# Two key and value buffers for all sixteen sample units, and an earlier w_out load, in a decoder step

## The chip, the cores and the metric

The kernel runs on one core of a Trainium2 chip. The metric is the device time of one execution in microseconds (us), as the median of the runs. A difference of up to about 0.2%, 3 us here, can't be told from no change.

## What is computed

One decoder layer is applied to a prompt (256 tokens) and to eight samples of 8 new tokens, each of which has 1,024 past positions in a paged cache. All data is float32.

```
proj = x @ w_in                       # q, k, v of stick-breaking and of differential heads
sb_out = stick_breaking_attention(sb_q, [cache_sb_k, sb_k], [cache_sb_v, sb_v])
d_out  = differential_attention(d_q, [cache_diff_k, d_k], [cache_diff_v, d_v], lam, slopes)
x = layer_norm(alpha * x + concat(sb_out, rms_norm(d_out)) @ w_out)
logits = x @ w_router + b_router      # top 4 of 32 experts for each token
ffn = sum over chosen experts: gate * (swiglu(x @ w_gate_up[e] + b) @ w_down[e] + b_down[e])
y = layer_norm(alpha * x + ffn)
```

## The kernel before

The program has three blocks, with a barrier of all engines between them. The first projects x, attends for the samples and then for the prompt. The second projects with w_out, norms and routes. The third runs the experts: it streams 12 MB of weights for each of 32 experts through a ring.

**The ring.** `slot[0]` to `slot[11]` hold 1 MB each (128 partitions of 8 KB). In the expert block, slots 0 to 7 take `w_gate_up` and 8 to 11 take `w_down`. In the first block the same slots are the buffers of the samples: `K_raw[0]` is slots 0 and 1, `V_raw[0]` 2 and 3, `K_raw[1]` 4 and 5, `V_raw[1]` 6 and 7, `K_raw[2]` 8 and 9, `V_raw[2]` 10 and 11. Slots 8 to 11 first serve the projection (`w_half`, `sample_rows`, `upper`, `key_rows`), and at the end of the block they take `w_out`, 1 MB each.

**The units.** The sample attention is cut into 16 units: unit u is one sample of one head group, 0 to 7 stick-breaking, 8 to 15 differential. A unit needs 2 MB of past keys (one indirect DMA, L239) and 2 MB of past values (four indirect DMAs, L246), both issued by POOL. `buf(u)` says which buffer a unit uses: `u % 2` for units below `THIRD` = 10, and from there on 2, 0, 1, 2, 0, 1.

**The order of POOL.** After a start, iteration u issues `keys(u + 3)` and then `values(u + 1)`. `keys` waits on `keys_turned` until the unit that had this buffer before was transposed by DVE (L1117, two transposes for each half of a unit's keys). `values` waits on `mixed` until the matmuls of the unit that had this buffer before are through (L702 for past values, L708 for the unit's own rows, whose last one raises `mixed`). The first unit in buffer 2 waits for neither; it waits for the projection to be done with slots 8 to 11.

**The order of the consumers.** In iteration u, DVE transposes half 0 of unit u + 1 (`turn_keys`), works on unit u and transposes half 1 of unit u + 1. PE, in iteration u, scores, mixes unit u - 1 in three pieces (`mix_values`), of which the first waits for all four value transfers of the unit (`values_loaded`), and the last ends with `mixed`. After the sixteenth unit, PE turns its rows (L716) and scores the first prompt heads (L762), which ACT waits for (L1031).

**The order of SP.** For each unit, SP copies the unit's own 8 value rows (`load_own`, L335) once its buffer is free. After the last, it loads `w_out` (L391) and eight of the twelve slots of expert 0 (L259), two at a time, each pair behind a wait for the slots it overwrites. SP's transfers go through queue q1, POOL's through queue q0; both are served by the same 16 DMA engines.

Of the kernel before, what the change touches and what calls it, by code (L numbers as in the profile page):

```python
# [21 lines left out]
PROMPT, DEC_B, DEC_T = 256, 8, 8  # L22
# [124 lines left out]
def decoder_step(nc, a, out, consts, scratch):  # L147
# [5 lines left out]
    with ExitStack() as ctx:  # L153
# [5 lines left out]
        def sem(name):  # L159
            return ctx.enter_context(nc.semaphore(name))  # L160
# [36 lines left out]
        side_done, side_copied = ([sem(f"side_done{b}") for b in SIDES], [sem(f"side_copied{b}") for b in SIDES])  # L197
        upper_copied = sem("upper_copied")
        key_rows_out, sample_keys_out, values_out = sem("key_rows_out"), sem("sample_keys_out"), sem("values_out")
# [19 lines left out]
        page_i = small_i[0:DEC_B, 208:216]  # L219
        UNITS = [(y, b) for y in range(2) for b in range(DEC_B)]  # L220
        N_UNITS = len(UNITS)
        THIRD = DEC_B + 2

        def buf(u):

            return u % 2 if u < THIRD else (u - THIRD + 2) % 3

# [4 lines left out]
        def before_in_buffer(u):  # L232

            return max((v for v in range(u) if buf(v) == buf(u)), default=None)
# [15 lines left out]
        def load_weights(sp, e, s):  # L250

            if s < KD:
                src = a["w_gate_up"][0, bass.ds(e, 1), s * P:(s + 1) * P, :].rearrange("e p n -> (e p) n")
                dst = slot[s]
            else:
                j = s - KD
                src = a["w_down"][0, bass.ds(e, 1), 2 * j * P:(2 * j + 2) * P, :].rearrange("e (r p) n -> p (e r) n", p=P)
                dst = slot[s].rearrange("p (r n) -> p r n", r=2)
            sp.dma_start(dst, src).then_inc(w_loaded[s], 16)  # L259
# [6 lines left out]
        def nth(y, use):  # L266

            order = FIRST_SIDE if use in FIRST_SIDE else SECOND_SIDE
            side = y if use in FIRST_SIDE else 1 - y
            earlier = (len(SECOND_SIDE) if use in FIRST_SIDE else len(FIRST_SIDE)) * y  # L270
            return side, earlier + order.index(use) + 1
# [30 lines left out]
        keys_turned, blocks_ready, scored, z_used = sem("keys_turned"), sem("blocks_ready"), sem("scored"), sem("z_used")  # L302
# [6 lines left out]
        mixed, o_copied, o_turned, mix_stored = sem("mixed"), sem("o_copied"), sem("o_turned"), sem("mix_stored")  # L309
# [19 lines left out]
        with nc.Block() as block:  # L329
            @block.sync  # L330
            def _(sp):
                def load_own(u):

                    y, b = UNITS[u]
                    sp.dma_start(v_own[buf(u)][0:DEC_T, :], v_new[8 * b:8 * b + 8, 2, y * 512:(y + 1) * 512]  # L335
                                 ).then_inc(own_loaded[buf(u)], 16)

                def half_used(i):

                    n, second = divmod(i, 2)  # L340
                    y, kind = divmod(n, 3)
                    if kind == 0 or second:
                        side, count = nth(y, ("sample_q", "keys1", "values1")[kind])
                        sp.wait_ge(side_done[side], count)
                    else:
                        sp.wait_ge(w_half_used, 2 * y + kind)

                def load_halves(first, end):

                    for i in range(first, end):  # L350
                        if i >= 3:
                            half_used(i - 3)
                        n, second = divmod(i, 2)
                        sp.dma_start(w_half[i % 3], w_in[512 * second:512 * second + 512, n * 512:(n + 1) * 512].rearrange(
                            "(k p) n -> p k n", p=P)).then_inc(w_half_loaded[i % 3], 16)

                def rows_out(y, use):

                    side, count = nth(y, use)
                    sp.wait_ge(side_copied[side], count)  # L360
                    if use == "sample_k":
                        sp.dma_start(out[(NAMES[3 * y + 1], 2)], sample_rows[64:128, :]).then_inc(sample_keys_out, 16)
                    elif use == "sample_v":
                        sp.dma_start(out[(NAMES[3 * y + 2], 2)], v_new[0:64, 2, y * 512:(y + 1) * 512]
                                     ).then_inc(values_out, 16)
                    elif use in ("keys0", "keys1"):
                        sp.dma_start(out[(NAMES[3 * y + 1], int(use[-1]))], key_rows).then_inc(key_rows_out, 16)
                    else:
                        sp.dma_start(out[(NAMES[3 * y + 2], int(use[-1]))],
                                     v_new[:, int(use[-1]), y * 512:(y + 1) * 512]).then_inc(values_out, 16)  # L370

                sp.dma_start(page_i, a["page_table"]).then_inc(table_loaded, 16)
                sp.dma_start(ident, consts[:, 0:P]).then_inc(ident_loaded, 16)
                for b in (2, 0, 1):
                    sp.dma_start(x_in[0:BLOCKS[b][1], b, :], x_dram[b]).then_inc(x_loaded[b], 16)
                sp.dma_start(pick_run, consts[0:DEC_B + 1, CONST_W:]).then_inc(pick_loaded, 16)
                load_halves(0, 3)
                sp.dma_start(tab[:, P:], consts[:, P:CONST_W]).then_inc(tab_loaded, 16)
                for i, n in enumerate(("lambda_q1", "lambda_k1", "lambda_q2", "lambda_k2")):
                    sp.dma_start(lam_in[:, i * HD:(i + 1) * HD], a[n].to_broadcast([P, HD])).then_inc(lam_loaded, 16)  # L380
                load_halves(3, 5)
                rows_out(0, "keys0")
                rows_out(0, "sample_k")
                load_halves(5, 7)
                rows_out(0, "keys1")
                rows_out(0, "sample_v")
                load_own(0)
                load_own(1)

                def load_w_out(j):  # L390
                    sp.dma_start(slot[8 + j].rearrange("p (r n) -> p r n", r=2),  # L391
                                 a["w_out"][0, 2 * j * P:(2 * j + 2) * P, :].rearrange("(r p) n -> p r n", p=P)
                                 ).then_inc(w_out_loaded, 16)

                for u in range(2, N_UNITS):
                    if u == 2:
                        rows_out(0, "values0")
                        load_halves(7, 9)
                        rows_out(0, "values1")
                    if u == 4:  # L400
                        load_halves(9, 11)
                    if u == 5:
                        rows_out(1, "keys0")
                    if u == 6:
                        load_halves(11, 12)
                        rows_out(1, "sample_k")
                        rows_out(1, "keys1")
                    if u == 7:
                        rows_out(1, "sample_v")
                        rows_out(1, "values0")  # L410
                    if u == 8:
                        rows_out(1, "values1")
                    v = before_in_buffer(u)
                    if v is not None:
                        sp.wait_ge(mixed, v + 1)
                    load_own(u)

                sp.wait_ge(keys_turned, 2 * (N_UNITS - 2))
                load_w_out(0)
                load_w_out(1)  # L420
                sp.wait_ge(keys_turned, 2 * (N_UNITS - 1))
                load_weights(sp, 0, 0)
                load_weights(sp, 0, 1)
                sp.wait_ge(mixed, N_UNITS - 2)
                load_w_out(2)
                load_w_out(3)
                sp.wait_ge(keys_turned, 2 * N_UNITS)
                load_weights(sp, 0, 4)
                load_weights(sp, 0, 5)
                sp.wait_ge(mixed, N_UNITS - 1)  # L430
                load_weights(sp, 0, 2)
                load_weights(sp, 0, 3)
                sp.wait_ge(mixed, N_UNITS)
                load_weights(sp, 0, 6)
                load_weights(sp, 0, 7)
                sp.wait_ge(key_rows_out, 4 * 16)
                sp.wait_ge(sample_keys_out, 2 * 16)
                sp.wait_ge(values_out, 6 * 16)
# [1622 lines left out]
```

## Time and profile before

| | |
|---|---|
| median of 3 runs | 1475.11 us (1474.9 to 1475.49) |
| the profiled execution | 1477.24 us |
| its span, first to last instruction | 1474.9 us |
| PE busy | 1311.1 us (89%) |
| DVE busy | 470.6 us (32%) |
| mean granted TensorE clock | 0.907 |
| moved by DMA | 508.03 MB, 344 GB/s in the mean |

The busy shares are means over stages with different limits: the sample units run from about 35 to 320 us, the prompt attention to 381, the second block to about 440, and the experts fill the rest. A stage has to be read by itself.

### The profile page before, as it was taken

The numbers are of one execution on the slowest core, as the hardware profiler recorded it, in microseconds if no ns is written. First come the engines' busy times: TensorE is split into PE (matmuls) and PEld (weight loads), VectorE is DVE, ScalarE is ACT, GpSimd is POOL, SyncE is SP. The second block draws the span as 40 slices with busy tenths as digits, with TensorE's granted clock in tenths as the row PEclk, the third lists the DMA queues.
The fourth block names the chain that finished last, engine by engine and source line by source line (L and its number), as shares of the span: only waits on it lengthen the run. The fifth ranks groups of instructions, "written<-read, shape, count | busy, mean of one in ns | idle before, by whom it ended". The sixth has DMA issues, their size and how long they took to land.

```text
span 1474.9 us, 19251 instructions
## 1 busy us (share of the span) xinstructions
PE 1311.1 (89%) x7180; PEld 504.8 (34%) x7181; DVE 470.6 (32%) x806; ACT 207.4 (14%) x495; POOL 123.0 (8%) x155
## 2 busy tenths in 40 slices
PE   8799998866888999899989999899989999989993
PEld 6346444434453222232323222232223222223221
DVE  1144354536454222222222222222222322222225
ACT  1143343335311000000000000000000000000001
POOL 2003134300001000000000000000000000000000
PEclk9989997765877999999999999999999989999997
DMA  9538689780235999999999999799999999999991
GB/s 355 212 130 332 246 332 397 290 364 1 97 150 212 412 416 417 418 417 417 416 418 417 417 417 416 280 399 417 417 418 417 416 365 414 417 419 417 416 412 39
DMA packets 99939, 508.03 MB, mean 344 GB/s; under 512 B 10893, under 2 KB 11021, under 8 KB 65082
## 3 DMA queue, kind: packets, MB, share of 16 engines
q1 hardware_dynamic: 85522, 431.14, 72.4%
q0 software_dynamic: 14240, 76.03, 13.2%
q8 instruction: 29, 0.48, 0.1%
q10 hardware_dynamic: 136, 0.28, 0.1%
q14 instruction: 12, 0.10, 0.0%
HBM read 501.91 MB, written 5.24 MB: 344 GB/s over the span
## 4 chain that ended last, share of the span: by engine, by line
PE 56%; DVE 7%; DMA 2%; SPq 1%; ACT 1%; issue 1%; ACTq 0%; DVEq 0%; POOLq 0%; POOL 0%
PE psum L1802 30%; PE psum L1832 18%; PE psum L1772 6%; DMA arena<-in_w_gate_up 2%; DVE arena L1956 2%; DVE arena L1960 2%; PE psum L1822 2%; DVE arena L1952 2%; SPq L259 1%; ACT arena L1886 1%; DVE arena L1953 1%; PE psum L1853 0%; DVE arena L2013 0%; DVE arena L2010 0%; DVE arena L1923 0%
## 5 line engine op out<-in xcount | busy, mean ns | idle before, releaser
L1802 PE MATMUL psum<-arena 128*64 128x512 f32 x2112 | 476.7, 598 | 3.3 <-issue 2.2
L1923 DVE SCALAR_TENSOR_TENSOR arena<-psum,arena 128x1024 f32<-128x1024 f32 (+2 forms) x132 | 128.1, 1010 | 591.8 <-PE psum L1772 591.4
L1832 PE MATMUL psum<-arena 128*64 128x512 f32 x1056 | 275.0, 681 | 22.7 <-ACT arena L1886 22.7
L1802 PEld LDWEIGHTS psum<-arena 128*64 128x64 f32 x2112 | 146.1, 137 | 323.0 <-issue 315.4
L1832 PEld LDWEIGHTS psum<-arena 128*64 128x64 f32 x1056 | 82.4, 155 | 194.6 <-issue 163.5
L1772 PE MATMUL psum<-arena 64*128 64x512 f32 (+1 forms) x396 | 107.5, 632 | 0.9 <-ACT arena L1890 0.9
L1884 ACT ACTIVATE arena<-arena 128x512 f32<-128x512 f32 x33 | 20.8, 632 | 577.7 <-DVE arena L1952 577.7
L1743 POOL COPY small_i<-small_i 128x1 int32 (+1 forms) x34 | 6.2, 183 | 1045.8 <-PE psum L1764 887.7
L1117 DVE STREAM_TRANSPOSE arena<-arena 128x1024 f32<-128x1024 f32 x64 | 74.9, 1215 | 0.3 <-DVE arena L1144 0.2
L548 PE MATMUL psum<-arena 128*128 128x512 f32 x128 | 66.7, 656 | 9.1 <-DMA arena<-in_w_in 5.5
L1952 DVE TENSOR_SCALAR arena<-psum 128x512 f32<-128x512 f32 x33 | 22.9, 693 | 135.3 <-PE psum L1802 135.3
L1781 PE MATMUL psum<-arena 1*64 1x512 f32 x272 | 37.0, 612 | 29.2 <-DVE arena L1953 28.3
L1890 ACT ACTIVATE arena<-psum 128x512 f32<-128x512 f32 x33 | 19.8, 600 | 280.9 <-PE psum L1832 280.9
L1772 PEld LDWEIGHTS psum<-arena 64*128 64x128 f32 (+1 forms) x396 | 26.5, 167 | 79.3 <-issue 79.3
L637 PE MATMUL psum<-arena 128*32 128x264 f32 x512 | 46.4, 492 | 3.1 <-issue 2.3
L702 PE MATMUL psum<-arena 128*16 128x128 f32 x1024 | 42.4, 302 | 4.6 <-DVEq L1219 4.5
L1746 POOL DMA_INDIRECT arena<-x_rows,small_i x34 | 40.1, 1179 | 26.8 <-POOL small_i L1743 26.8
L548 PEld LDWEIGHTS psum<-arena 128*128 128x128 f32 x128 | 24.3, 206 | 34.8 <-issue 23.6
L536 PE MATMUL psum<-arena 128*128 128x256 f32 x128 | 32.6, 412 | 0.8 <-ACT arena L817 0.8
L246 POOL DMA_INDIRECT arena<-in_cache_diff_v,small_i x32 | 30.0, 939 | 38.7 <-PE psum L708 31.1
L1822 PE MATMUL psum<-arena 128*128 128x128 f32 x132 | 22.7, 297 | 9.7 <-DVE arena L1960 9.7
L246 POOL DMA_INDIRECT arena<-in_cache_sb_v,small_i x32 | 30.1, 940 | 11.6 <-issue 7.9
(235 smaller groups left out, 932.6 us busy)
## 6 DMA issues: line engine op xcount, KB each, us to landing
arena<-in_w_gate_up SPq DMA_DIRECT2D x256, 1024.0 KB, 15.8
arena<-in_w_down SPq DMA_DIRECT2D x128, 1024.0 KB, 14.3
arena<-in_w_in SPq DMA_DIRECT2D x12, 1024.0 KB, 7.9
arena<-in_w_out SPq DMA_DIRECT2D x4, 1024.0 KB, 10.4
out<-arena SPq DMA_DIRECT2D x12, 256.0 KB, 2.3
arena<-in_x_prompt SPq DMA_DIRECT2D x4, 512.0 KB, 5.0
arena<-in_b_gate_up ACTq DMA_DIRECT2D x68, 4.0 KB
arena<-in_ln_g SPq DMA_DIRECT2D x2, 512.0 KB, 6.5
```

Source lines behind the costliest of these rows:

```text
L246: pool.indirect_dma_start(V_raw[buf(u)][:, j * 1024:(j + 1) * 1024], None, value_runs[y], bass.IndirectOffsetOnAxis(ap=value_run[:, j, b:b ...
L548: ins = nc.tensor.matmul(psum[:, bank, :], xT[:, k, b * P:(b + 1) * P], w, start=(k == 0), stop=(k == KD - 1))
L637: ins = nc.tensor.matmul(z_of(u, h)[32 * g:32 * g + 32, :], q_blocks[u % 2][:, j, :], T[:, j, :], start=(y == 0 and d == 0), stop=(y == 1 ...
L702: nc.tensor.matmul(psum[32 * g:32 * g + 16, O_BANK, 0:P], w_past[n][:, r:r + 16], V_raw[buf(u)][:, pg * 512 + g * P:pg * 512 + (g + 1) * P ...
L1117: ins = nc.vector.transpose(turned[:, :, :, d, :], raw[:, :, :, 2 * h + d, :])
L1746: pool.indirect_dma_start(xg, None, x1_dram, bass.IndirectOffsetOnAxis(ap=idx_now, axis=0)).then_inc(gathered, 16)
L1772: ins = nc.tensor.matmul(psum[0:nt, banks[h], :], scatter[r, t0:t0 + nt], y_rows[r, :], start=True, stop=True)
L1802: ins = nc.tensor.matmul(psum[64 * h:64 * h + 64, n, :], x_k, slot[k][:, col:col + 512], start=False, stop=(k == KD - 1))
L1822: ins = nc.tensor.transpose(psum[:, 3, c * P:(c + 1) * P], hid[:, c * P:(c + 1) * P], ident)
L1832: ins = nc.tensor.matmul(psum[64 * h:64 * h + 64, 4, :], h_k, slot[s][:, col:col + 512], start=(k == 0), stop=(k == KD - 1))
L1923: ins = nc.vector.scalar_tensor_tensor(out=r, in0=psum[0:nt, banks[h]:banks[h] + at_once, :], scalar=item_gate[0:nt, b, col], in1=r, op0=A ...
L1952: nc.vector.tensor_scalar(gate_in, psum[:, 0, :], LIMIT, None, ALU.min).then_inc(gate_clamped, 1)
```

## The change

`THIRD` becomes 16, so `buf(u)` is `u % 2` for every unit and no unit uses slots 8 to 11. These are free from the end of the projection on. SP loads `w_out` into them inside its loop over units: one transfer of 1 MB each ahead of `load_own` of units 11, 12, 13 and 14; the first has the waits that `values` had for the third buffer. The two pairs of `w_out` transfers behind the loop are gone. The waits of the expert weights are unchanged.

```
-        THIRD = DEC_B + 2
+        THIRD = N_UNITS
...
                     if u == 8:
                         rows_out(1, "values1")
+                    if u == 11:
+                        side, count = nth(1, "values1")
+                        sp.wait_ge(side_done[side], count)
+                        side, count = nth(1, "sample_v")
+                        sp.wait_ge(side_copied[side], count)
+                        sp.wait_ge(key_rows_out, 4 * 16)
+                        sp.wait_ge(sample_keys_out, 2 * 16)
+                    if u in (11, 12, 13, 14):
+                        load_w_out(u - 11)
                     v = before_in_buffer(u)
                     if v is not None:
                         sp.wait_ge(mixed, v + 1)
                     load_own(u)
 
-                sp.wait_ge(keys_turned, 2 * (N_UNITS - 2))
-                load_w_out(0)
-                load_w_out(1)
                 sp.wait_ge(keys_turned, 2 * (N_UNITS - 1))
                 load_weights(sp, 0, 0)
                 load_weights(sp, 0, 1)
-                sp.wait_ge(mixed, N_UNITS - 2)
-                load_w_out(2)
-                load_w_out(3)
                 sp.wait_ge(keys_turned, 2 * N_UNITS)
```

On SP, from the own rows of unit 9 on, the kernel before has these rows. L335 is a unit's own rows, `in_w_out` and `in_w_gate_up` name what is loaded, and a wait stands behind the transfer that it holds.

```order
L335 DMA arena<-arena 8x512 [waits mixed] x2
L335 DMA arena<-arena 8x512
L335 DMA arena<-arena 8x512 [waits mixed] x5
L391 DMA arena<-in_w_out 128x2x1024 [waits keys_turned]
L391 DMA arena<-in_w_out 128x2x1024
L259 DMA arena<-in_w_gate_up 128x2048 [waits keys_turned]
L259 DMA arena<-in_w_gate_up 128x2048
L391 DMA arena<-in_w_out 128x2x1024 [waits mixed]
L391 DMA arena<-in_w_out 128x2x1024
L259 DMA arena<-in_w_gate_up 128x2048 [waits keys_turned]
```

The changed kernel has these rows at the same place.

```order
L335 DMA arena<-arena 8x512 [waits mixed] x3
L391 DMA arena<-in_w_out 128x2x1024 [waits key_rows_out,sample_keys_out,side_copied7,side_done7]
L335 DMA arena<-arena 8x512 [waits mixed]
L391 DMA arena<-in_w_out 128x2x1024
L335 DMA arena<-arena 8x512 [waits mixed]
L391 DMA arena<-in_w_out 128x2x1024
L335 DMA arena<-arena 8x512 [waits mixed]
L391 DMA arena<-in_w_out 128x2x1024
L335 DMA arena<-arena 8x512 [waits mixed] x2
L259 DMA arena<-in_w_gate_up 128x2048 [waits keys_turned]
L259 DMA arena<-in_w_gate_up 128x2048
L259 DMA arena<-in_w_gate_up 128x2048 [waits keys_turned]
```

The four `w_out` rows moved up between the own rows of the last units, and the first four weight rows now stand together behind the own rows of units 14 and 15.

On POOL, before, these are the keys of unit 10, the values of 8, the keys of 11, the values of 9, the keys of 12 and the values of 10.

```order
L239 DMA arena<-in_cache_diff_k,small_i 128x4096 [waits side_done7]
L246 DMA arena<-in_cache_diff_v,small_i 128x1024 [waits mixed]
L246 DMA arena<-in_cache_diff_v,small_i 128x1024 x3
L239 DMA arena<-in_cache_diff_k,small_i 128x4096 [waits keys_turned]
L246 DMA arena<-in_cache_diff_v,small_i 128x1024 [waits mixed]
L246 DMA arena<-in_cache_diff_v,small_i 128x1024 x3
L239 DMA arena<-in_cache_diff_k,small_i 128x4096 [waits keys_turned]
L246 DMA arena<-in_cache_diff_v,small_i 128x1024 [waits key_rows_out,sample_keys_out,side_copied7,side_done7]
```

The changed kernel has the same transfers in the same order, with these waits.

```order
L239 DMA arena<-in_cache_diff_k,small_i 128x4096 [waits keys_turned]
L246 DMA arena<-in_cache_diff_v,small_i 128x1024 [waits mixed]
L246 DMA arena<-in_cache_diff_v,small_i 128x1024 x3
L239 DMA arena<-in_cache_diff_k,small_i 128x4096 [waits keys_turned]
L246 DMA arena<-in_cache_diff_v,small_i 128x1024 [waits mixed]
L246 DMA arena<-in_cache_diff_v,small_i 128x1024 x3
L239 DMA arena<-in_cache_diff_k,small_i 128x4096 [waits keys_turned]
L246 DMA arena<-in_cache_diff_v,small_i 128x1024 [waits mixed]
```

No row moved on POOL. The keys of unit 10 and the values of unit 10 now wait for a unit before them, and in every later row the value waited for is that of two units back where it was three.

## Rows read from the trace of the kernel before

**Rows 1.** Stages: busy us of each engine (instructions), PE clock, DMA share, GB/s
```profile
core 0: us, PE busy (x) PEld busy (x) DVE busy (x) ACT busy (x) POOL busy (x), PEclk, DMA share, GB/s
215.00:275.00 60.00, 50.45 (x570) 26.12 (x568) 30.73 (x56) 23.28 (x88) 25.93 (x28) 0.77 1.00 400
276.00:290.00 14.00, 12.37 (x134) 6.12 (x133) 7.18 (x16) 5.05 (x19) 4.17 (x5) 0.74 0.50 160
...
329.00:380.00 51.00, 28.45 (x140) 20.96 (x140) 33.65 (x65) 26.38 (x54) 0.00 (x0) 0.55 0.00 0
450.00:1450.00 1000.00, 932.94 (x4114) 294.12 (x4115) 256.36 (x371) 64.46 (x105) 46.30 (x68) 0.95 0.98 400
```

**Rows 2.** Timeline of PE: start, duration, instructions, idle before and its releaser
```profile
275.90 0.62 PE L708 MATMUL psum<-arena 8*16 8x128 f32 x8
...
295.12 0.63 PE L702 MATMUL psum<-arena 128*16 128x128 f32 x16 [0.55 <-DVEq L1219]
...
301.08 0.62 PE L708 MATMUL psum<-arena 8*16 8x128 f32 x8
...
306.11 1.06 PE L702 MATMUL psum<-arena 128*16 128x128 f32 x16
...
315.81 3.62 PE L702 MATMUL psum<-arena 128*16 128x128 f32 x64 [0.66 <-DVEq L1219]
319.36 0.62 PE L708 MATMUL psum<-arena 8*16 8x128 f32 x8
...
320.73 2.06 PE L762 MATMUL psum<-arena 64*128 64x128 f32 x32
```

**Rows 3.** Timeline of POOL: issues of keys and values, units 14, 12, 15, 13, 14, 15
```profile
248.96 0.94 POOL L239 DMA_INDIRECT arena<-in_cache_diff_k,small_i  x1 [5.17 <-DVE arena L1117]
...
251.94 0.94 POOL L246 DMA_INDIRECT arena<-in_cache_diff_v,small_i  x1 [2.04 <-PE psum L708]
...
260.49 0.94 POOL L239 DMA_INDIRECT arena<-in_cache_diff_k,small_i  x1 [3.89 <-DVE arena L1117]
264.33 0.94 POOL L246 DMA_INDIRECT arena<-in_cache_diff_v,small_i  x1 [2.90 <-PE psum L708]
...
276.83 0.94 POOL L246 DMA_INDIRECT arena<-in_cache_diff_v,small_i  x1 [7.82 <-PE psum L708]
...
289.58 0.94 POOL L246 DMA_INDIRECT arena<-in_cache_diff_v,small_i  x1 [8.09 <-PE psum L708]
```

**Rows 4.** Landing of the five key transfers issued from 215 to 262 us
```profile
DMA to landing us min/median/max: 10.3/12.2/14.2
```

**Rows 5.** Landing of the four value transfers issued from 276 to 281 us
```profile
DMA to landing us min/median/max: 3.9/5.8/6.0
```

**Rows 6.** Timeline of DVE: the transposes that free and that need keys
```profile
270.92 2.35 DVE L1117 STREAM_TRANSPOSE arena<-arena 128x1024 f32<-128x1024 f32 x2
...
289.93 2.37 DVE L1117 STREAM_TRANSPOSE arena<-arena 128x1024 f32<-128x1024 f32 x2
```

**Rows 7.** DMA queues from 294 to 301 us: packets, MB, share of 16 engines
```profile
q1 hardware_dynamic: 398, 1.56, 54.6%
q0 software_dynamic: 377, 1.37, 48.4%
```

**Rows 8.** DMA queues from 301 to 304 us
```profile
q1 hardware_dynamic: 106, 0.84, 67.5%
q0 software_dynamic: 103, 0.40, 33.1%
```

**Rows 9.** DMA queue of POOL from 292 to 293 us
```profile
q0 software_dynamic: 15, 0.06, 14.9%
```

**Rows 10.** Timeline of SP: the issues behind its loop over units
```profile
290.01 0.95 SPq L391 DMA_DIRECT2D arena<-in_w_out  x2
291.01 0.97 SPq L259 DMA_DIRECT2D arena<-in_w_gate_up  x2
301.77 0.89 SPq L391 DMA_DIRECT2D arena<-in_w_out  x2
302.70 12.35 SPq L259 DMA_DIRECT2D arena<-in_w_gate_up  x4
```

**Rows 11.** Timeline of ACT: the first prompt activation
```profile
321.94 1.03 ACT L1031 ACTIVATE arena<-psum 128x1024 f32<-128x1024 f32 x1 [1.52 <-PE psum L762]
```

## The prediction

> **What bounds the kernel now.** I read the busy time by stage first, since the change touches only the last six sample units and what stands behind them. [rows 1] shows four stages. From 215 to 275 us, the units with three buffers, the DMA engines are busy all the time (share 1.00, 400 GB/s), yet from 276 to 290 us, in units of the same kind, the share is 0.50. So DMA does not bound the units: POOL runs ahead of them as far as the buffers allow, and then stops. From 329 to 380 us, the prompt attention, the DMA engines do nothing. From 450 us on, the experts run at a share of 0.98: that stage is a stream of weights, and it starts when routing is done. A delay anywhere on the chain of sample units, prompt and routing therefore moves the end by its full size, and a transfer that comes early into the ring gains nothing as long as it is there by then.
>
> Next the timeline of PE, which sets the pace of the units. The sample units end one after another with L708, at 276.5, 301.7 and 320.0 us for units 11, 13 and 15 [rows 2]; two units take 25.2 us, so one takes 12.6 us. No row of this stretch names a transfer as what PE, ACT or DVE waited for. After unit 15 there is no cover left: PE scores the first prompt heads at 320.73 us, and ACT's first prompt activation waited for just that [rows 2, 11]. So the mix of unit 15, which begins at 315.81 us, is on the path.
>
> **What the early w_out is worth: nothing.** PE reads w_out in the second block, after 381 us. Before, it was issued at 290.01 and 301.77 us [rows 10], and the stage from 329 us on has no transfer in flight [rows 1], so it had been there for 50 us. No term of the sum comes from it. Its cost is its place among the other transfers.
>
> **What the missing third buffer costs in units 10 to 14.** Each unit's loads are issued one unit later. The values of unit 13 went out at 264.33 us, when unit 10 was mixed; now they wait for unit 11, mixed at 276.52 us, which is when unit 14's went out before (276.83) [rows 2, 3]. They are needed by L702 at 295.12 us [rows 2]: 18.3 us from issue to need. The keys of unit 15 went out at 260.49 us; now they wait for the second half of unit 13, transposed at 270.92 + 2.35 = 273.27 us, and DVE needs them at 289.93 us [rows 6]: 16.6 us. The landings to set beside these: 14.2 us was the longest of keys behind a full queue [rows 4], so 2.4 us remain before anything is added.
>
> What is added is w_out, 1.05 MB beside each unit's 4.19 MB. At the 419 GB/s that the queues of rows 7 move (2.93 MB in 7 us) a key or value load takes 5.0 us and a w_out transfer 2.5 us, 12.5 us for a unit that takes 12.6. I follow the queue of POOL, served in order. Keys of 14 end at about 269, values of 12 at 276, keys of 15 run from 276 to 282 and land at about 283.5, 6.5 us ahead of need; values of 13 end at 288.5 and land at about 290, 5 us ahead. The step from end to landing, 1.7 us, is chosen so that this bookkeeping gives the landings of before. By the mean of 400 GB/s [rows 1] a unit's 5.24 MB take 13.1 us and the queue falls back by 0.5 us a unit, 2 us over four, still inside the 5 us. So I cost these units at nothing, and what hides the loads is the work of one unit, 12.6 us. If that cover failed, PE would wait for what is missing in each unit.
>
> **What it costs in unit 15.** Here is the term. The values of unit 15 were issued at 289.58 us [rows 3]. Now they wait for unit 13, mixed at 301.08 + 0.62 = 301.70 us [rows 2], so POOL issues them at about 302.0. Need is at 315.81, which leaves 13.8 us. Alone they would make it: from issue of the first to landing of the last it took 3.75 + 5.9 = 9.7 us in an idle queue [rows 5]. They are not alone. SP's own wait for unit 13 (own rows of unit 15) ends at the same 301.70, and behind it stand four weight transfers whose slots are all free by then, 4.2 MB. In the kernel before SP also issued at this time, but the values had been on their way since 292.
>
> How two full queues share is what the per-queue rows show. From 294 to 301 us, w_out and values: 1.56 against 1.37 MB, 398 against 377 packets [rows 7]. From 301 to 304 us, gate_up weights and values: 0.84 against 0.40 MB, but 106 against 103 packets [rows 8]. The turn goes by packets, and the packets of w_gate_up (rows of 8 KB) carry twice those of the values (rows of 4 KB). So values beside these weights get 0.40 / 3 = 0.133 MB/us, about 0.14 for full seconds without the edges. The Trainium skill (DMA: Bandwidth & Descriptors, section on queues, rings and completion order) says that each engine takes turns between the queues at packet granularity; by that rule, the trace agrees (106 against 103). The same page (SWDGE vs HWDGE vs iDMA) gives a packet as preferably at most 4096 B, by which both queues would get the same bytes; the trace shows 7.9 KB a packet on q1, so the measurement decides, and the equal split is the first rival below.
>
> The sum. First packets come 1.9 to 3.1 us after POOL's first issue (the upper end is 289.58 to about 292.7, since only 15 packets were seen until 293 [rows 9]): 303.9 to 305.1. Then 2.10 MB at 0.133 to 0.14 MB/us, 15.0 to 15.8 us, as the 4.2 MB on the other side last just as long (0.84 / 3 = 0.28 MB/us, 15 us) and two more weights are issued when unit 14 is mixed. Landing is 1.0 to 1.7 us after. That is 319.9 to 322.6 us against a need at 315.81: late by 4.1 to 6.8 us, and I take 5.4. PE's first piece of unit 15 waits for all four transfers; behind it on PE stand the rest of unit 15, its rows, and the prompt scores, for which ACT waits, and so everything.
>
> **The clock behind the stall.** The mix of unit 15 runs at the 1.2 GHz level now (0.62 us for L708, as at 276), the scores behind it at 2.4 GHz. With PE idle for 5 us ahead of it, either may change. At the high level the 64 matmuls take about 64 x 0.63 / 16 = 2.5 us, not 3.6, a gain of 1.3 with L708 [rows 2]; at the low one the scores take at most twice 2.06, a loss of 2.1. I take zero and put both in the range. The Trainium skill (TensorE: Matmul & The Clock Gate, section on what is actually happening) has idle time lead to the low level, which by it makes the loss the likelier of the two.
>
> In total: 1477.24 + 5.4 = 1482.6 for the profiled execution, whose time lies 2.1 us above the median of the runs, so 1480.5 us for the median.
>
> **The rivals.**
> - *The queues split bytes, not packets.* For it: w_out and values did [rows 7]; against it: [rows 8], if only over 3 us. Values at 0.209 MB/us take 10.0 us, end at 314.5, land at 315.9: late by 0.1 to 1, and 1475.6 us. This is the case on the other side, no change. It decides where the rate passes 2.10 / 13.1 = 0.16 MB/us, at which the delay falls under 3 us. Chance 0.12, with anything else that brings the values in time.
> - *Units 11 to 14 stall too*, since w_out takes the last 0.1 us of each unit's DMA time. For it: the share of 1.00 [rows 1]; against it: the 5 us in hand, from the sums above. It needs over 1.2 us lost in each of four units; at twice that, the values of unit 13 or the keys of unit 15 come 3 to 5 us late, and the total is about 1484.5. Chance 0.07.
> - *Faster*, with the values in time and the clock at the higher level from there on: 1.3 us from the mix, 2 more from prompt matmuls that run at the low level now. 1472 us. Nothing speaks for it but that the clock depends on when work falls. Chance 0.03.
> - The forecast, late values in unit 15 alone: 0.78.
>
> **How the numbers follow.** A delay of 4.1 to 6.8 with the clock's -1.3 to +2.1 gives 1477.9 to 1484.0; I widen it below by 0.6 to 1477.3, for a share of the queues that is less uneven than in those 3 us, and to 1484.5 above for the second rival. Within 0.2% is what a measurement can't tell from no change. The forecast's own low tail reaches under 3 us in about one case in twenty; with it, same is 0.16, faster 0.03, slower 0.81.
>
> **What the profile would show.** Right: PE's times the same as before up to 315.8 us; POOL's keys and values of units 11 to 15 issued one unit later; the queue of POOL at about a third of the bytes from 304 to 319 us; the mix of unit 15 starting at about 321 us, with a transfer as the releaser; and the same shift at the start of the experts. Wrong: the mix starting by 317 us; a wait for a transfer in units 11 to 14; or a shift that the prompt attention or routing gives back, which would mean that something there waits for a thing other than the sample units.

## The result

| | median | against before, 95% interval |
|---|---|---|
| before | 1475.06 us (12 runs) | |
| changed | 1481.33 us (12 runs) | 1.0042 [1.0027, 1.0056] |
| changed, again beside other kernels | 1479.54 us (7 runs) | 1.0033 [1.0021, 1.0045] |

In microseconds the ratios are +6.2 [4.0, 8.3] and +4.9 [3.1, 6.6]. The forecast was 1480.5, range 1477.3 to 1484.5. The span of the profiled execution went from 1474.9 to 1478.9 us, 4.0 us and so less than the medians say. The main reason lies ahead of the change: this execution was already 2.5 us early when the keys of unit 9 were issued (194.94 us, before 197.42), in a part that the change doesn't touch. So I compare the two traces from a common point behind that, the end of unit 13 (L708 before, L711 now; three lines were added above it).

The timeline of PE in the changed kernel answers to [rows 2].

```profile
273.32 0.62 PE L711 MATMUL psum<-arena 8*16 8x128 f32 x8
...
292.39 0.63 PE L705 MATMUL psum<-arena 128*16 128x128 f32 x16 [0.55 <-DVEq L1222]
...
298.42 0.62 PE L711 MATMUL psum<-arena 8*16 8x128 f32 x8
...
310.90 0.62 PE L711 MATMUL psum<-arena 8*16 8x128 f32 x8
...
318.33 3.61 PE L705 MATMUL psum<-arena 128*16 128x128 f32 x64 [5.84 <-DMA arena<-in_cache_diff_v,small_i]
321.87 0.62 PE L711 MATMUL psum<-arena 8*16 8x128 f32 x8
...
323.39 3.79 PE L765 MATMUL psum<-arena 64*128 64x128 f32 x32
```

The mix of unit 15 is the only row of the sample units that waits for a transfer. Unit 13 ends at 299.04 us and the mix starts at 318.33, 19.29 us later; before it was 315.81 - 301.70 = 14.11. The stall is 5.2 us; the other 0.66 us of the 5.84 were there before, with another releaser. Behind it stands a second difference: the prompt scores take 3.79 us where they took 2.06.

The timeline of ACT in the changed kernel, first prompt activation, answers to [rows 11].

```profile
325.52 1.02 ACT L1034 ACTIVATE arena<-psum 128x1024 f32<-128x1024 f32 x1 [2.59 <-PE psum L765]
```

From the start of the mix to this activation it is 7.19 us now and was 6.13. From the end of unit 13 it is 26.48 us and was 20.24: 6.24 us later, of which 5.18 are the wait and 1.06 the slower clock. The whole of it reaches the second block: from this activation to PE's first matmul there it is 59.14 us in both traces.

Not all of it reaches the experts in this profile. These are PE's first 16 matmuls with `w_out` and the first matmuls of the experts, two lines of before and two of the changed kernel.

```profile
381.08 5.35 PE L1430 MATMUL psum<-arena 128*64 128x512 f32 x16 [1.05 <-PEq L329]
...
458.77 13.95 PE L1802 MATMUL psum<-arena 128*64 128x512 f32 x64 [0.41 <-issue]
...
384.66 3.65 PE L1433 MATMUL psum<-arena 128*64 128x512 f32 x16 [1.05 <-PEq L329]
...
461.51 13.85 PE L1805 MATMUL psum<-arena 128*64 128x512 f32 x50
```

From the end of unit 13 to the first matmul of the experts it is 157.07 us before and 162.47 now, 5.4 us more and not 6.2. The 16 matmuls with `w_out` took 1.7 us less here, at a granted clock of 1.00 where it was 0.68 before; 0.9 us of that was lost again by the first matmul of the experts. In the second profile of the changed kernel these 16 matmuls took 5.35 us as before, and the experts began 6.3 us late.

The issues of POOL answer to [rows 3] (keys of 15, values of 13, 14 and 15).

```profile
270.85 0.94 POOL L239 DMA_INDIRECT arena<-in_cache_diff_k,small_i  x1 [4.43 <-DVE arena L1120]
274.25 0.94 POOL L246 DMA_INDIRECT arena<-in_cache_diff_v,small_i  x1 [2.46 <-PE psum L711]
...
286.89 0.93 POOL L246 DMA_INDIRECT arena<-in_cache_diff_v,small_i  x1 [7.97 <-PE psum L711]
...
299.35 0.94 POOL L246 DMA_INDIRECT arena<-in_cache_diff_v,small_i  x1 [7.80 <-PE psum L711]
```

The values of unit 15 go out 0.31 us after unit 13 is mixed. SP's timeline shows what goes out beside them, and it answers to [rows 10].

```profile
299.11 0.62 SPq L335 DMA_DIRECT2D arena<-arena  x1
299.77 1.88 SPq L259 DMA_DIRECT2D arena<-in_w_gate_up  x4
```

Four weight transfers leave between 299.77 and 301.7 us. The two queues from 304 to 317 us answer to [rows 7, 8].

```profile
DMA packets 1008, 5.48 MB, mean 422 GB/s; under 512 B 112, under 2 KB 112, under 8 KB 566
q1 hardware_dynamic: 505, 3.61, 66.2%
q0 software_dynamic: 502, 1.86, 35.4%
```

505 packets against 502, and 3.61 MB against 1.86. The values got 0.143 MB/us for 13 us. The landing of the four value transfers (7.6 us for the first, 15.2 for the last, 303.07 + 15.2 = 318.3) ends where the mix starts.

```profile
DMA to landing us min/median/max: 7.6/11.4/15.2
```

The stages of [rows 1] now read so (the third is the prompt part, the last the experts).

```profile
215.00:275.00 60.00, 51.06 (x584) 26.71 (x583) 30.15 (x56) 22.78 (x85) 21.88 (x24) 0.75 0.99 396
276.00:290.00 14.00, 12.37 (x137) 6.15 (x130) 7.89 (x14) 4.93 (x19) 4.81 (x6) 0.75 0.91 359
...
329.00:384.00 55.00, 26.47 (x140) 19.68 (x140) 36.49 (x68) 28.58 (x56) 0.00 (x0) 0.63 0.00 2
450.00:1450.00 1000.00, 932.17 (x4100) 294.33 (x4101) 257.96 (x381) 64.40 (x105) 46.27 (x68) 0.95 0.98 400
```

The stretch from 276 to 290 us filled from a DMA share of 0.50 to 0.91: the loads moved there, with w_out between them. The experts are as they were.

### The profile page after: what moved, and what is told of

It is laid out like the page before. It is cut to its first block, busy times and chain, and to the rows that moved or that the text cites. A ratio compares the mean times of both kernels' runs of the same rounds, so it can differ in the third digit from the quotient of the medians.

```text
span 1478.9 us, 19251 instructions
## 1 busy us (share of the span) xinstructions
PE 1305.1 (88%) x7180; PEld 502.3 (34%) x7181; DVE 470.5 (32%) x806; ACT 207.0 (14%) x495; POOL 122.7 (8%) x155
## 4 chain that ended last, share of the span: by engine, by line
PE 53%; DVE 7%; DMA 4%; SPq 3%; ACT 1%; issue 1%; ACTq 0%; DVEq 0%; POOLq 0%; POOL 0%
PE psum L1805 28%; PE psum L1835 17%; PE psum L1775 6%; DMA arena<-in_w_gate_up 4%; SPq L259 3%; DVE arena L1963 1%; DVE arena L1959 1%; DVE arena L1955 1%; PE psum L1825 1%; DVE arena L1956 1%; ACT arena L1889 1%; PE psum L1856 1%; DVE arena L2016 0%; DVE arena L2013 0%; DVE arena L1926 0%
## 5 line engine op out<-in xcount | busy, mean ns | idle before, releaser
L705 PEld LDWEIGHTS psum<-arena 128*16 128x16 f32 x1024 | 26.9, 104 | 16.9 <-issue 15.2
## 6 DMA issues: line engine op xcount, KB each, us to landing
arena<-in_w_out SPq DMA_DIRECT2D x4, 1024.0 KB, 11.3
```

The source lines that it names most:

```text
L705: nc.tensor.matmul(psum[32 * g:32 * g + 16, O_BANK, 0:P], w_past[n][:, r:r + 16], V_raw[buf(u)][:, pg * 512 + g * P:pg * 512 + (g + 1) * P ...
```

## The experiments

My theory was that the loss is the wait in unit 15, that the wait comes from the expert weights beside its values, and that its size comes from turns by packets of unequal size. The rivals were a loss in units 10 to 14, a wait that the late issue makes by itself, and a fixed preference for SP's queue. Each kernel was timed in five rounds beside the kernel before, in two sets: weights wait, w_out late and w_out last in the first, the others in the second, with the changed kernel once more. Each difference is taken to the kernel before of the same set. The table reads the profiled execution of each, in us from the end of unit 13: start of the mix of unit 15, from there to ACT's first prompt activation, from that to the second block, the sum of the three, and the start of the experts' first matmul, the last two as differences to before. The last column is the timed difference to before with its interval.

| kernel | mix starts | to ACT | to block 2 | sum, less before | experts, less before | timed |
|---|---|---|---|---|---|---|
| before | 14.11 | 6.13 | 59.14 | 0 | 0 |  |
| changed | 19.29 | 7.19 | 59.14 | +6.2 | +5.4 | +6.2 [4.0, 8.3] |
| changed, again | 19.49 | 7.19 | 59.15 | +6.5 | +6.3 | +4.9 [3.1, 6.6] |
| weights wait | 14.10 | 6.03 | 60.07 | +0.8 | +2.4 | +0.1 [-1.0, 1.5] |
| w_out late | 16.49 | 5.58 | 60.06 | +2.8 | +3.9 | +4.7 [2.5, 6.8] |
| w_out last | 19.73 | 7.19 | 59.14 | +6.7 | +6.6 | +4.7 [3.0, 6.3] |
| rows of 4 KB | 15.41 | 7.19 | 60.05 | +3.3 | +4.8 | +1.8 [0.4, 3.2] |
| two weights early | 14.11 | 6.13 | 59.13 | 0.0 | 0.0 | +1.0 [-0.7, 2.8] |
| busy stall | 20.10 | 4.24 | 60.06 | +5.0 | +6.2 | +4.3 [2.5, 5.9] |

The profile columns show one execution, the last column the medians of 7 to 12. That they differ by up to 3 us is no contradiction: the rows of 4 KB, for one, were profiled in the slowest of their 11 runs.

**The changed kernel once more**, to have it beside the others of the second set.

> The changed kernel once more, beside the others of this call: 1.0042 of the kernel before, a wait of 5 to 6 us for the values of unit 15.

It came out at the lower end of the first interval (1.0033), with nearly the same wait (6.04 us in its profile). The two measurements overlap from +4.0 to +6.6.

**Weights wait.** SP holds the weights until the values of unit 15 have landed.

```
+                sp.wait_ge(values_loaded[buf(N_UNITS - 1)], 64 * use_of(N_UNITS - 1))
                 sp.wait_ge(keys_turned, 2 * (N_UNITS - 1))
                 load_weights(sp, 0, 0)
```

> The changed kernel, but SP holds the eight weight transfers of expert 0 until the values of unit 15 have landed. My theory (the 5 us come from the weights that share the DMA engines with the values of unit 15): the values have the queue alone, land 9.7 us after their first issue, some 4 us before need, and no transfer is named as what PE waited for; the scores behind it run at the 2.4 GHz level again, and the time is that of the kernel before within 0.2% (1475 us). Rival one (two buffers or the early w_out cost something elsewhere): PE still waits for nothing here, but the time stays at 1480 to 1482. Rival two (the values are late for being issued late, whatever is beside them): the wait of 5 us stays.

The ratio is 1.0001 [0.9993, 1.001]. The timeline of PE in this kernel shows the mix of unit 15 without a transfer as releaser, and the scores at 2.06 us.

```profile
311.64 3.62 PE L706 MATMUL psum<-arena 128*16 128x128 f32 x64 [0.66 <-DVEq L1223]
...
316.46 2.06 PE L766 MATMUL psum<-arena 64*128 64x128 f32 x32
```

The values were issued at 297.84 us, and SP, which waits for their landing, issued the first weight at 306.85: 9.0 us alone, against 19 beside the weights. Two buffers and the early w_out are still in this kernel, so together they cost nothing that can be measured. Both rivals fall, the first by the timed result. The profile alone would not have done it: it reached the experts 2.4 us later than before, with PE at the lower clock level in the last matmuls of the prompt and in most of the first ones with `w_out` (6.61 us, before 5.35).

**w_out late.** Two buffers, w_out behind the loop as before.

```
-                    if u in (11, 12, 13, 14):
-                        load_w_out(u - 11)
...
+                load_w_out(0)
+                load_w_out(1)
                 sp.wait_ge(keys_turned, 2 * (N_UNITS - 1))
                 load_weights(sp, 0, 0)
                 load_weights(sp, 0, 1)
+                load_w_out(2)
+                load_w_out(3)
```

> Two buffers as in the changed kernel, but w_out back behind the loop over units, in the order of the kernel before (w_out 0 and 1, weights 0 and 1, w_out 2 and 3, weights 4 and 5). Theory that the queues take turns by packets: w_out has packets of half the size of the weights', so in its first 8 us the values get 0.20 MB/us and not 0.14; they end about 11.5 us after their first packet and land about 1 to 2 us late; the mix of unit 15 waits 1 to 2.5 us (5.8 in the changed kernel). Time 1476 to 1479. Rival (SP's queue takes two thirds of the bytes whatever it carries): the wait stays at 5 to 6 us and the time at 1481.

The queues from 302 to 306 us, where SP's is at w_out:

```profile
q1 hardware_dynamic: 222, 0.84, 53.0%
q0 software_dynamic: 210, 0.79, 48.9%
```

Near equal packets and near equal bytes, so the rival that SP's queue takes two thirds of the bytes whatever it carries is out. The wait shrank to 3.04 us, 2.4 of them new. The expected wait was 1 to 2.5 us, set beside the changed kernel's 5.8, so it is missed by 0.5; the rival's 5 to 6 is much further off. The median of 1478.29 us lies in the expected 1476 to 1479; the ratio's +4.7 is above the profile's +2.8, and its interval takes both in.

**Rows of 4 KB.** The same bytes of the same weights, each slot in two transfers of half rows. The first half raises a semaphore that nothing else uses here; SP waits for all eight at the end of the block.

```
+                    sp.dma_start(slot[s][:, 0:1024], src[:, 0:1024]).then_inc(first_half, 16)
+                    sp.dma_start(slot[s][:, 1024:2048], src[:, 1024:2048]).then_inc(w_loaded[s], 16)
```

> The changed kernel, but the weights of expert 0 that are loaded in the first block go as two transfers of 4 KB rows each, the same bytes at the same place in the order. Theory by packets: both queues get half, 0.2 MB/us; the values land 12 to 14 us after POOL's first issue plus the tail, within 1 us of need; the wait for a transfer is 0 to 2 us and the time within 0.3% of the kernel before. Rival (two thirds of the bytes to SP's queue by its rank or its faster issue, whatever the packets): wait of 5 to 6 us, 1480 to 1481.

The queues from 304 to 313 us in this kernel:

```profile
q0 software_dynamic: 510, 1.89, 53.1%
q1 hardware_dynamic: 480, 1.72, 48.3%
```

The values got 0.21 MB/us where they had 0.143, only from the size of the rows beside them. The mix started 15.41 us after unit 13 where it had been 19.3 to 19.7. The time fell to +1.8 [0.4, 3.2], where the changed kernel of the same set had +4.9 [3.1, 6.6]; the intervals just touch. The wait of this profile was 4.26 us and not 0 to 2. Most of the excess does not come from the transfer. PE's timeline shows unit 14 at the higher clock level here:

```profile
308.85 0.85 PE L713 MATMUL psum<-arena 128*16 128x128 f32 x24
309.63 0.41 PE L719 MATMUL psum<-arena 8*16 8x128 f32 x8
...
315.26 3.62 PE L713 MATMUL psum<-arena 128*16 128x128 f32 x64 [4.26 <-DMA arena<-in_cache_diff_v,small_i]
```

L719, the end of unit 14, takes 0.41 us and not 0.62. Unit 14 ended 10.19 us after unit 13, where it was 12.48 in every other kernel of the table, so need came 2.3 us earlier. The granted clock of this unit was 0.83 here and 0.50 before. The landing, 15.0 us after POOL's first issue, was as expected; against the need of the kernel before it is 1.2 us late, where I had written within 1. My figure for the wait assumed one pace of PE.

The edit also spreads SP's issues: the first four weights leave within 4.6 us and not 1.9. Both queues were full in the window shown (53.1% and 48.3% of the engines' time), so its split of the bytes does not depend on that.

**w_out last.** Two buffers, and w_out behind all weights, after unit 15. What shares with the values is as in the changed kernel; what shares with units 11 to 14 is gone.

```
-                    if u in (11, 12, 13, 14):
-                        load_w_out(u - 11)
...
                 load_weights(sp, 0, 6)
                 load_weights(sp, 0, 7)
+                for j in range(4):
+                    load_w_out(j)
```

> Two buffers, w_out behind the loop and behind all weights of expert 0. The early w_out is gone, and what is beside the values of unit 15 is as in the changed kernel. Theory (w_out's place among units 11 to 14 costs and gives nothing): a wait of 5 to 6 us at the mix of unit 15 and 1480 to 1482 us, as the changed kernel. Rival (part of the loss is w_out beside the keys and values of units 11 to 14): 1477 to 1479. Before w_out is needed, at about 385 us, it lands at about 340, so there is no new wait in either.

The mix started at 19.73 us with a wait of 6.27, just above the expected 5 to 6, and the time is +4.7 [3.0, 6.3], not to be told from the changed kernel in either measurement. The early w_out takes no part in the loss that these intervals can show.

**Two weights early.** Weights 0 and 1 go out ahead of the own rows of unit 15.

```
+                    if u == 15:
+                        sp.wait_ge(keys_turned, 2 * (N_UNITS - 1))
+                        load_weights(sp, 0, 0)
+                        load_weights(sp, 0, 1)
                     v = before_in_buffer(u)
```

> The changed kernel, but weights 0 and 1 of expert 0, whose slots are free once unit 14's keys are transposed, go out ahead of the own rows of unit 15, at about 289 us and not 302. Beside the values of unit 15 stand then only weights 4 and 5 (2.1 MB, 7.5 us at 0.28 MB/us), and from 314 on two more. Theory: in these 7.5 us the values move 1.0 MB, the rest goes at the full rate, they land at about the time of need: wait of 0 to 1.5 us. The values of unit 14 now share with weights 0 and 1 and land 3 us ahead of need, so no wait there. Time 1474 to 1477. Rival (the wait depends on the issue, not on what is beside it): 5 us stay; rival two (the contention moves to unit 14): a wait in front of the mix of unit 14.

There is no wait for a transfer in unit 14 and none in unit 15, and every figure of the table is as before; the ratio is 1.0007 [0.9995, 1.0019]. With half of the bytes beside the values, the last of them landed 0.8 us before need (315.6 against 316.36 us), and the stall is gone.

**Busy stall.** This is the changed kernel with five extra matmuls ahead of PE's wait for the values of unit 15; their result is not used.

```
+                        if u == N_UNITS - 1:
+                            for _ in range(5):
+                                nc.tensor.matmul(psum[:, 7, :], ident, tab[:, 0:BANK], start=True, stop=True)
```

> The changed kernel with five extra matmuls (128x512, into a bank that nothing holds anything in) ahead of PE's wait for the values of unit 15, so that PE works through most of the stall. They are extra work only and end before the values land. Theory (the stall costs its length and a lower clock level behind it, since PE idles): the scores of the first prompt heads take 2.06 us as in the kernel before and not 3.79, perhaps the mix 2.5 and not 3.6; the stall's end does not move; 1.7 to 3 us less than the changed kernel, 1477 to 1479. Rival (the level depends only on when the work falls, not on the idle time): 3.79 us stay, and so does the time.

PE's timeline in this kernel:

```profile
314.83 6.93 PE L700 MATMUL psum<-arena 128*128 128x512 f32 x10
321.69 1.94 PE L708 MATMUL psum<-arena 128*16 128x128 f32 x64
323.56 0.41 PE L714 MATMUL psum<-arena 8*16 8x128 f32 x8
...
324.72 2.06 PE L768 MATMUL psum<-arena 64*128 64x128 f32 x32
```

Both the mix (1.94 us, was 3.62) and the scores (2.06) ran at the 2.4 GHz level (granted clock 1.00, in the changed kernel 0.50), and from the mix to ACT it took 4.24 us where it took 7.19. Behind the four stalls in which PE idled for 4.26 to 6.27 us, the scores took 3.6 to 3.8 us each time. So what PE does in the stall sets the level behind it: that part of the theory held, in one profile. It is not every wait that lowers it: behind the 3.04 us of w_out late the scores took 2.06. The gain in time did not come. The extra work was longer than I reckoned, since five matmuls show as ten records of 0.7 us, and it ran up to the start of the mix, 1.0 us after the values had landed (305.6 + 15.1 = 320.7 us); and the prompt part took 60.06 us and not 59.14, all of it in its last eight matmuls (see the last section). What is left in the profile is 1.2 to 1.4 us. The timed +4.3 lies 0.6 below the +4.9 beside it, which the intervals don't tell from nothing.

## Why the prediction was right

**The bound and the path: right.** PE waited for no transfer before unit 15, and the shift passed through the prompt part in full (59.14 us both times). The forecast also had the same shift at the start of the experts, and counted a shift that routing gives back as a sign of being wrong. The second profile has 6.3 of its 6.5 us there, the first 5.4 of 6.2, by the clock level at which the first matmuls with `w_out` ran. So the path held, and what moved in the first profile was the pace of PE on it.

**w_out early, worth nothing: right**, shown by the kernel with w_out last, whose time can't be told from that of the changed kernel.

**Units 10 to 14 at nothing: right, with less in hand than I wrote.** The keys of unit 15 landed 11.5 us after their issue at 270.85, so at 282.4, with DVE needing them at 287.23: 4.9 us ahead where I had 6.5. The last values of unit 13 were issued at 277.98 and took 11.3 us: 289.3 for a need at 292.39, 3.1 us ahead where I had 5. I had let the queue run at 419 GB/s; the stretch moved 396.

**The values of unit 15, late by 5.4: measured 5.2** in the one profile and 5.4 in the other. Its parts held too: 0.133 to 0.14 MB/us was 0.143, packets were near equal (505 to 502), landing to need was as summed. The first rival, bytes in equal parts, was refuted on the changed kernel and then made true by hand with the 4 KB rows.

**The clock at zero: off by 1.1 us.** I had put a gain of 1.3 and a loss of 2.1 in the range. The mix stayed at the low level as before; the scores fell to it, 3.79 us for 2.06. Only 1.06 of the 1.7 us reach ACT, whose start relative to the scores is the safer measure, since ends of matmuls in the trace are modelled. With this term the sum is 6.2 us in the first profile and 6.5 in the second, against timed differences of +6.2 [4.0, 8.3] and +4.9 [3.1, 6.6]. That the first pair agrees to a tenth is chance, since the profile is one execution and the time a median. The forecast of 5.4 left this loss out and still came to 0.8 us below one difference and 0.5 above the other; the medians don't resolve the term, the profiles do. The price of the other side was off too: I had 2.5 us for the 64 matmuls of the mix at the high level, scaled from short groups, and the busy stall shows 1.94, so the gain there would be 1.9 us and not 1.3.

**What the profile would show:** one line was wrong beside that on the experts. I wrote that PE's times would be those of before up to 315.8 us. They were the same relative to each other, but 2.7 us early as a whole, by what varies between executions.

## What to carry to other kernels

Before a buffer is taken away, follow the last load of the stage and not the steady ones: it is the load whose free buffer comes at the same moment as the start of the next stage's transfers. Reckon its rate by packets: where two queues were full in these traces, each got about as many packets (505 to 502, 222 to 210, 480 to 510), so 4 KB rows beside 8 KB rows got a third of the bytes. If such a load is on the path, hold the transfers that have time (here for 9 us), send some of them in an earlier gap, or cut their rows; the first two removed the stall. Keeping PE busy through the stall gave a faster start behind it, but no time that could be measured. And where a few microseconds are at stake, don't read them off one profile: in places that the change doesn't touch, the profiles here differ by 0.9 us (the last matmuls of the prompt) and by up to 3.0 us (the first ones with `w_out`, 3.65 to 6.61) with the clock level.

## What the runs showed of the hardware

- A value load of 2.1 MB took from the first issue to the landing of the last transfer 9.0 us alone, 15 us beside a full queue of 4 KB rows, 16 us beside w_out and then weights (w_out late), and 19 us beside 8 KB rows.
- The prompt part behind the units took 59.13 to 59.15 us in five profiles and 60.05 to 60.07 in four, and nothing in between. The whole difference stands in its last eight matmuls. Up to their start it is 56.91 to 56.93 us in all nine profiles; then they take 1.16 us in the five and 2.08 us in the four. These are the lines of before and of weights wait, with a granted clock of 1.00 and 0.50:

```profile
378.87 1.16 PE L798 MATMUL psum<-arena 128*128 128x128 f32 x8 [0.75 <-ACT arena L1057]
...
374.60 2.08 PE L802 MATMUL psum<-arena 128*128 128x128 f32 x8 [0.75 <-ACT arena L1061]
```

So it is the clock level of one group. What decides the level stays open: it does not go with the stall, since two kernels without one have 59.1 (before, two weights early) and one has 60.1 (weights wait).

- Unit 14 took 12.48 us in eight profiles and 10.19 in one (rows of 4 KB), at a granted clock of 0.50 and 0.83. By that, the stall in front of a load can differ between executions of one kernel by up to 2.3 us, but this was seen in one profile only. The changed kernel's 12 runs spread over 10.7 us, those of before over 5.3 beside them and over 8.4 in the 26 runs of a later set; that the unit's pace adds to the spread is not shown.
